# A bidirectional gated recurrence: both scan directions in one masked product per level

**Profiler page.** One profiled execution on the slowest core, in us unless ns is written; L12 is line 12 of the kernel. 1 busy time (PEld: TensorE's weight loads), 2 busy tenths in 40 slices (PEclk: granted clock), 3 DMA queues, 4 the chain that ended last, 5 costly groups with the idle time before them and its releaser, 6 DMA issues. The chain is left out here.

```text
span 4616.9 us, 55146 instructions
## 1 busy us (share of the span) xinstructions
PE 4106.9 (89%) x19374; PEld 2383.0 (52%) x19374; DVE 3093.6 (67%) x6472; ACT 1007.2 (22%) x1581; POOL 703.9 (15%) x548
## 2 busy tenths in 40 slices
PE   7999999989997779999998877998887779989998
PEld 5776775555554445544444555564454444434443
DVE  1656552577889977766663666368897978756664
ACT  2111110222335431100001154213334441000000
POOL 0000000002221112222220000001221113322220
PEclk9999999999998889999999999999998889999999
DMA  4111132229997889999992100116887889999994
GB/s 152 39 38 40 37 108 79 75 87 381 374 358 296 314 326 385 371 402 399 389 375 69 37 1 20 66 51 244 316 304 292 311 301 397 411 381 385 385 402 177
DMA packets 294118, 1104.90 MB, mean 239 GB/s; under 512 B 30960, under 2 KB 133488, under 8 KB 224880
## 3 DMA queue, kind: packets, MB, share of 16 engines
q0 software_dynamic: 74752, 539.00, 29.3%
q1 hardware_dynamic: 142512, 312.81, 19.2%
q10 hardware_dynamic: 76608, 249.86, 14.1%
HBM read 1007.18 MB, written 94.37 MB: 239 GB/s over the span
## 5 line engine op out<-in xcount | busy, mean ns | idle before, releaser
L779 POOL DMA_INDIRECT room_p<-in_uv,ga_eidx_p x512 | 686.2, 1340 | 3115.2 <-DVEq L806 1961.5
L1339 PE MATMUL ex_psF_p<-ex_vst_p,ex_gh_p 128*128 128x512 f32 x1848 | 816.1, 597 | 25.6 <-DVE ex_gh_p L1415 19.8
L805 DVE SCALAR_TENSOR_TENSOR ga_acc_p<-room_p,ga_ge_p,ga_acc_p 128x1024 f32<-128x1024 f32 x504 | 625.1, 1282 | 21.9 <-issue 1.7
L791 DVE CUSTOM_DVE_ANT_0 room_p<-room_p,hx_p 128x1024 f32<-128x1024 f32 x512 | 605.9, 1219 | 15.5 <-DMA room_p<-in_uv,ga_eidx_p 11.5
L1339 PEld LDWEIGHTS ex_psF_p<-ex_vst_p,ex_gh_p 128*128 128x128 f32 x1848 | 351.8, 192 | 456.3 <-issue 444.8
L1339 PE MATMUL ex_psF_p<-eh_ust_p,ex_gh_p 128*128 128x512 f32 x1224 | 535.2, 596 | 11.9 <-DVE ex_gh_p L1415 11.9
L899 PE MATMUL sl_psH_p<-h_hi_p,eh_uhi_p 128*128 128x384 bf16 x1056 | 352.8, 334 | 86.0 <-DVE eh_ulo_p L865 60.9
L865 DVE TENSOR_TENSOR eh_ulo_p<-eh_ust_p,eh_uhi_p 128x1024 bf16<-128x1024 f32 x256 | 311.1, 1224 | 126.5 <-ACT eh_uhi_p L858 108.8
L1339 PEld LDWEIGHTS ex_psF_p<-eh_ust_p,ex_gh_p 128*128 128x128 f32 x1224 | 233.6, 191 | 308.2 <-issue 308.1
L899 PE MATMUL sl_psH_p<-h_lo_p,eh_uhi_p 128*128 128x384 bf16 x1056 | 352.2, 334 | 0.0
L899 PE MATMUL sl_psH_p<-h_hi_p,eh_ulo_p 128*128 128x384 bf16 x1056 | 351.6, 333 | 0.0
(11 more groups left out here) (252 smaller groups left out, 5815.1 us busy)
## 6 DMA issues: line engine op xcount, KB each, us to landing
eh_ust_p<-in_uT SPq DMA_DIRECT2D x256, 512.0 KB, 8.2
ex_vst_p<-in_uv ACTq DMA_DIRECT2D x154, 512.0 KB, 8.3
eh_ust_p<-in_uv ACTq DMA_DIRECT2D x102, 512.0 KB, 8.5
gates<-gt_gs_p ACTq DMA_DIRECT2D x24, 2048.0 KB, 7.9
ex_gst_p<-gates SPq DMA_DIRECT2D x128, 384.0 KB, 16.2
hidden<-eh_ge_p ACTq DMA_DIRECT2D x204, 192.0 KB, 5.6
ex_est_p<-hidden SPq DMA_DIRECT2D x204, 192.0 KB, 16.2
rec_wst<-in_ada_w SPq DMA_DIRECT2D x48, 512.0 KB, 3.5
```

Of the source, the lines that this page charges most:

```text
L779: self.nc.gpsimd.indirect_dma_start(self.slot[s % self.RING], None, self.uv, bass.IndirectOffsetOnAxis(self.eidx[:, s:s + 1], 0)).then_inc ...
L791: nc.vector.tensor_tensor_reduce(out=row, in0=row, in1=self.hx[:, s // W, :], scale=1.0, scalar=0.0, op0=ALU.mult, op1=ALU.add, accum_out= ...
L805: nc.vector.scalar_tensor_tensor(acc[:], row, self.gw[:, s:s + 1], acc[:], op0=ALU.mult, op1=ALU.add)
L1339: last = nc.tensor.matmul(psF[:, t, x, :], gh[n % 3][:, P * t:P * t + P], vbuf[vslot[n]][:, BANK * x:BANK * x + BANK], start=(n == 0), sto ...
```

**Timings so far.**

| what | value |
|---|---|
| time, median of 3 | 4609.01 us (4603.92 to 4616.82) |
| the profiled execution: its time, its span | 4616.82 us, 4616.9 us |
| mean granted TensorE clock, span | 0.952 |
| stretch 300 to 400 us (inside the heads): PE, DVE, ACT busy | 95.23, 61.69, 14.48 us |
| one masked copy (`take`), DVE, mean | 873 ns |
| stretch over which six of the mixer's weight loads are issued, one head | 75.81 us |

**Task.**

```python
def step(S, inp):                       # one chunk; b = cumsum(log f)
    o_inter = einsum('bthk,bhkv->bthv', qc * exp(b), S)
    decay = exp(where(causal, b[:, :, None] - b[:, None, :], -inf))
    scores = einsum('btshk,bshk->bhts', qc[:, :, None] * decay, kc)
    o_intra = einsum('bhts,bshv->bthv', scores, vc)
    S_new = exp(b_end)[..., None] * S + einsum('bshk,bshv->bhkv', kc * exp(b_end[:, None] - b), vc)
    return S_new, o_inter + o_intra
...
q, f_fwd, f_bwd, i, g = split(h @ w_in, 5)      # k = sigmoid(-f), decay f = sigmoid(f), per direction
o_f, s_f = scan(q, v, fwd, s0_fwd)
o_b, s_b = scan(flip(q), flip(v), flip(bwd), s0_bwd)
y = rms_norm(o_f + flip(o_b), gn_w) * silu(g)
```

**Modification.** The two directions share one product per level: the query half of one direction and the key half of the other occupy complementary positions, so four rows (`KC`, `KD_`, `QC`, `QD`) hold operands for both, and the masks of the two directions are merged. A head has 13 steps in place of 20: 8 products, 2 transposes, and 3 others. The 20 quarters of the next head's projections are dealt out to these 13 steps by `QUARTERS`. DVE builds both directions of a level in one go (`grow`), with reads and writes that step through the tiles in three dimensions; the forget gates' complements are written by ScalarE in two strided halves.

```diff
+        TR0 = LEVELS + 1
+        UU, OO, NN = TR0 + 2, TR0 + 3, TR0 + 4
+        NB = NN + 1
+        QUARTERS = [sum((2, 2, 2, 2, 2, 2, 1, 1, 1, 1, 1, 1, 2)[:n]) for n in range(NB + 1)]
+        KC, KD_, QC, QD = range(4)
+        KF, KB, QB, QF = range(4)
+
+        def levels(s, l):
+
+            return lev0[s] if l == 0 else ring[l % 2]
+
...
                     if nxt is not None:
-                        project(nxt, n // 4, [n % 4])
+                        for f in range(QUARTERS[n], QUARTERS[n + 1]):
+                            project(nxt, f // 4, [f % 4])
                     else:
-                        while later.made < rest * (n + 1) // NB:
+                        while later.made < rest * QUARTERS[n + 1] // QUARTERS[NB]:
                             if later.made == 0:
                                 pe.wait_ge(psa_read, 5 * RH + 1)
                             later.pe(pe)
...
-                for n in range(15):
+                for n in range(LEVELS + 1):
                     piece(n)
                     pe.wait_ge(psb_read, NB * h + n + 1)
-                    pe.wait_ge(lvl, 15 * h + n + 1)
+                    pe.wait_ge(lvl, (LEVELS + 1) * h + n + 1)
                     if n == 0:
-                        tiles(0, h, ksum, zz["q"])
-                        continue
-                    d, l = divmod(n - 1, LEVELS)
-                    i = (n - 1) % 3
-                    tiles(n, h, zz[f"k{d}"] if l == 0 else kl[i], ql[i])
+                        tiles(0, s, lambda t: (ksum[:, P * t:P * t + P], zz["q"][:, P * t:P * t + P]))
+                    else:
+                        arr = levels(s, n - 1)
+                        tiles(n, s, lambda t: (arr[:, KC, P * t:P * t + P], arr[:, QC, P * t:P * t + P]))
+                done = ring[LEVELS % 2]
...
                     elif n in (FF_, FB_):
-                        nc.scalar.activation(zz[f"f{n - FF_}"][:], src, ACT.Sigmoid)
-                        nc.scalar.activation(zz[f"k{n - FF_}"][:], src, ACT.Sigmoid, scale=-1.0)
+                        nc.scalar.activation(fz[s][:, n - FF_, :], src, ACT.Sigmoid)
+                        for e in range(2):
+                            row = lev0[s][:, KC if e == n - FF_ else KD_, :]
+                            nc.scalar.activation(row.rearrange("p (b e) -> p b e", e=2)[:, :, e],
+                                                 src.rearrange("p (b e) -> p b e", e=2)[:, :, e], ACT.Sigmoid, scale=-1.0)
...
+            def grow(s, l):
+
+                h, n = 1 << (l - 1), T >> (l + 1)
+                src, dst = levels(s, l - 1), ring[l % 2]
+                prev, at = totals(s, l)
+                row = prev.shape[2]
+                for r in (KC, QC):
+                    d0, k0, q0 = r * T, r * T, (r + 1) * T
+                    o0, o1 = ((d if r == KC else 1 - d) * row + at for d in range(2))
+                    nc.vector.tensor_tensor(pieces(dst, d0, [4 * h, n], [T + 2 * h, 2], [1, h]),
+                                            pieces(src, k0, [4 * h, n], [2 * h, 2], [1, h]),
+                                            pieces(prev, o0 + 1, [4, n], [2, 2], [0, h]), ALU.mult)
+                    nc.vector.tensor_copy(pieces(dst, d0 + 2 * h, [4 * h, n], [T - 2 * h, 2], [1, h]),
+                                          pieces(src, q0 + 2 * h, [4 * h, n], [-2 * h, 2], [1, h]))
+                    nc.vector.tensor_tensor(pieces(dst, d0 + 3 * h, [4 * h, n], [T - 2 * h, 2], [1, h]),
+                                            pieces(src, k0 + 3 * h, [4 * h, n], [-2 * h, 2], [1, h]),
+                                            pieces(prev, o1 + 2, [4, n], [-2, 2], [0, h]), ALU.mult)
+                    nc.vector.tensor_copy(pieces(dst, d0 + h, [4 * h, n], [T + 2 * h, 2], [1, h]),
+                                          pieces(src, q0 + h, [4 * h, n], [2 * h, 2], [1, h]))
+
+            def whole(s):
+
+                l, h = LEVELS, P // 2
+                src, dst = (levels(s, i)[:].rearrange("p r (b e x) -> p r b e x", e=2, x=h) for i in (l - 1, l))
+                prev, at = totals(s, l)
+                pair = prev[:, :, at:at + 2 * NT].rearrange("p d (b e) -> p d b e", e=2)
+                for e in range(2):
+                    for r, d in ((KC, e), (QC, 1 - e)):
+                        other = pair[:, d, :, 1 - e].unsqueeze(2).to_broadcast([P, NT, h])
+                        nc.vector.tensor_tensor(dst[:, r + e, :, e, :], src[:, r, :, e, :], other, ALU.mult)
+                        nc.vector.tensor_copy(dst[:, r + 1 - e, :, e, :], src[:, r + 1, :, e, :])
...
                 dve.wait_ge(zsem, h + 1)
-                nc.vector.tensor_tensor(ksum[:], zz["k0"][:], zz["k1"][:], ALU.add)
+                nc.vector.tensor_tensor(ksum[:], lev0[s][:, KC, :], lev0[s][:, KD_, :], ALU.add)
                 dve.drain().then_inc(lvl, 1)
-                for n in range(1, 15):
-                    build(h, s, n)
-                    take(h, n - 1)
-                    if n == 5 and not (isinstance(h, int) and h == 0):
+                qe = zz["q"][:].rearrange("p (b e) -> p b e", e=2)
+                for d in range(2):
+                    fe = fz[s][:, d, :].rearrange("p (b e) -> p b e", e=2)
+                    for e in range(2):
+                        row = lev0[s][:, QC if e != d else QD, :].rearrange("p (b e) -> p b e", e=2)
+                        nc.vector.tensor_tensor(row[:, :, e], qe[:, :, e], fe[:, :, e], ALU.mult)
+                dve.drain().then_inc(lvl, 1)
+                take(h, s, 0)
+                for l in range(1, LEVELS):
+                    grow(s, l)
+                    dve.drain().then_inc(lvl, 1)
+                    take(h, s, l)
+                    if l == 3 and not (isinstance(h, int) and h == 0):
                         scale(h - 1)
-                    if n % LEVELS == 0:
-                        d = n // LEVELS - 1
-                        i = (n - 1) % 3
-                        grow(d, LEVELS, ql[i], qf[d], kl[i], kf[d], zz)
-                        dve.drain().then_inc(accr, 1)
-                take(h, 14)
+                whole(s)
+                dve.drain().then_inc(accr, 1)
+                take(h, s, LEVELS)
```

More of the change, by code:

```diff
@@ L224, in rec_mixer @@
         wst = sb("rec_wst", [P, 5, KD, P])
-        masks = sb("rec_masks", [P, 2 * LEVELS, P], I32)
+        masks = sb("rec_masks", [P, LEVELS, P], I32)
         gn = sb("rec_gn", [P, 1])
-        z = [{n: sb(f"rec_{n}{s}", [P, T]) for n in ("q", "g", "f0", "f1", "k0", "k1", "v")} for s in range(2)]
+        z = [{n: sb(f"rec_{n}{s}", [P, T]) for n in ("q", "g", "v")} for s in range(2)]
+        fz = [sb(f"rec_f{s}", [P, 2, T]) for s in range(2)]
+        lev0 = [sb(f"rec_lev0{s}", [P, 4, T]) for s in range(2)]
+        ring = [sb(f"rec_lev{i}", [P, 4, T]) for i in range(2)]
         ksum = sb("rec_ksum", [P, T])
[L229 to L233, removed]
+        tot = sb("rec_tot", [P, 2, 2 * T])
         acc = sb("rec_acc", [P, T])
@@ L270, in rec_mixer, with pieces @@
         inv, root = sem("rec_inv"), sem("rec_root")
-        NB = 20
-        TR0, UU, OO, NN = 15, 17, 18, 19
+        TR0 = LEVELS + 1
[6 more added lines that the diff above has]
+            return lev0[s] if l == 0 else ring[l % 2]
+        def pieces(arr, at, *dims):
+            whole = arr[:]
+            return bass.AP(whole.tensor, whole.offset + at, [whole.ap[0], *dims])
         block = ctx.enter_context(nc.Block())
@@ L320, in _ @@
                 pool.wait_ge(full, NB * h)
-                pool.wait_ge(accr, h)
+                pool.wait_ge(accr, 2 * h)
                 load(h)
@@ L355, in project, with tiles @@
                         last.then_inc(proj, 1)
[L357 to L363, removed]
+            def tiles(n, s, operands):
+                ps = psB[(n + s) % 2]
+                for t in range(NT):
+                    lhs, rhs = operands(t)
+                    last = nc.tensor.matmul(ps[:, C0 + P * t:C0 + P * t + P], lhs, rhs, start=True, stop=True)
                 last.then_inc(full, 1)
@@ L393, in head @@
                     pe.wait_ge(psb_read, NB * h + n + 1)
-                    pe.wait_ge(accr, 3 * h + d + 1)
+                    pe.wait_ge(accr, 2 * h + 1)
                     for t in range(NT):
-                        last = nc.tensor.transpose(psB[n % 2][:, C0 + P * t:C0 + P * t + P],
-                                                   kf[d][:, P * t:P * t + P], cst.ident[:])
+                        last = nc.tensor.transpose(psB[(n + s) % 2][:, C0 + P * t:C0 + P * t + P],
+                                                   done[:, (KF, KB)[d], P * t:P * t + P], cst.ident[:])
                     last.then_inc(full, 1)
@@ L405, in head @@
                         t = (0 if j == 3 else j + 1) if d == 0 else (0 if j == 3 else 4 - j)
-                        last = nc.tensor.matmul(psB[n % 2][:, BANK * d + P * j:BANK * d + P * j + P],
```

(43 more changed lines are left out.)

**Estimate beforehand.** TensorE was taken to set the pace; 62.7 us for 56 products, 10.8 us for waits between heads and 2.4 us at last steps summed to 75.9 us off 4609 us, and 4532 us was predicted, range 4510 to 4556.

**Effect.** Change in run time: -2.2%.

The kernel after takes 4506.55 us (median of 4, 4493.39 to 4513.15) where the kernel before takes 4608.88 us (median of 4): ratio 0.9776, 95% interval 0.9755 to 0.9798, 102.3 us less.

What follows compares the result with a forecast made beforehand.

Steps and rivals of the forecast that it cites:

- The products: On TensorE's path in the heads: 7 products a head fewer, 56 in all at 1.12 us, 62.7 us saved.
- The border between two heads: TensorE's wait for VectorE's sum of keys, 19.2 us in all: extra quarters hide 10.8 us, plus 2.4 us at last steps.
- a second quarter in five waits: First step of a head: one more quarter hides about 2.16 us of each of five waits, 10.8 us.
- at the last step: A second quarter ahead of a head's last step hides its 0.30 us, about 2.4 us over 8 heads.
- slow stretch: Product behind the gap, 2.50 us against 1.28 us later: a shorter gap might spare some 10 us more, not counted fully.
- its levels are hidden: VectorE's work per level, 4.4 us, stays hidden behind TensorE's 5.4 us while two quarters stand between products.
- The rival: VectorE's three-dimensional steps at 0.825 us each: a level takes 7.8 us, not 5.4; about 4667 us; chance of slower 0.04.
- a microsecond a head: Steps with one quarter (3.3 us), where VectorE lives on its lead: a microsecond or so a head may be lost before the transposes.

**Why the prediction fell short.**

The forecast was 4532 us, 4510 to 4556; the kernel takes 4506.55 us. The direction and the mechanism were right, one term of the sum was too small. In what follows a product is that of five 128x128 tiles, a quarter is one quarter of a projection of the next head, and a border is the passage from one head to the next. The mixer's end is read from the first matmul of the output projection behind it.

**The products: right.** The forecast took 1.12 us of PE's path for each of 56 products, 62.7 us. A product still takes 1.12 us of PE after the change. With the products removed but only one quarter at the first and last step of a head, as before the change, the mixer's end came 71.4 us earlier; the 8.7 us beyond 62.7 us are for the most part that run's borders. At two of them the clock did not fall, and at others it was low for less time: over the first six borders that run loses 32.6 us, reckoned as below, where the kernel before loses 39.8 us.

**The border between two heads: this term was too small, and it is the step that failed.** The forecast put it at 13.2 us (10.8 us for a second quarter in five waits, 2.4 us at the last step) and named some 10 us of slow stretch without counting them. With the quarters alone dealt anew, and all 15 products kept, the mixer ended 37.4 us earlier. From the traces: from the start of the closing product of a head (over `osq`) to the start of the next head's second product the kernel before takes 13.47 us for 6.59 us of work at full clock (1.15 for the closing product, 2.16 a quarter, 1.12 for the first product, 2.16 a quarter), the kernel after 12.69 us for 10.85 us of work (1.08, 4.32, 1.12 and 4.33: it has two more quarters there). Lost are 6.88 us and 1.84 us. At two borders, where the loop jumps, the kernel before takes 12.87 us and loses 6.28 us. So 5 x 5.04 + 2 x 4.44 = 34.1 us, with 0.30 us more at each of seven last steps 36.2 us. This is an estimate: it takes the border to the last head, where modulation rows stand in place of quarters, like the others.

Two things made the term too small:

- Two of the seven borders were left out. The wait for the sum of keys is listed five times (19.2 us); at the two borders where the loop over the heads jumps back to its start the trace names PE's gap "issue" (8.6 us in two). It lies one quarter earlier at the same border, and the quarter behind it is slow too (4.12 us, start to start 3.96 us for 2.16 us). All in all the idle time fell by 17.7 us, from 27.8 to 10.1 us, where 10.8 us were forecast.
- The clock was left out of the sum, though its price stood in the trace of before: the first product took 2.50 us for 1.28 us, and the quarter behind it 4.11 us for 2.33 us; start to start 6.23 us for 3.28 us, so 2.95 us a border. The granted clock there is 0.50 to 0.54, which is the lower of its two levels (1.2 GHz of 2.4) and a short piece of the upper one. With 15 useless matmuls in the gap of five borders the clock stayed at 1.00, and the mixer ended 15.2 us earlier (5 x 2.95 = 14.8 us). So the clock fell because PE stood idle, and a shorter gap spared more than its own length. Over seven borders the clock makes about 18 us of the 36.2 us, by an estimate from these rows (5 x 2.85 + 2 x 1.70; the first product behind the shorter gap still takes 1.22 us for 1.12 us). The Trainium skill says in "TensorE: Matmul & The Clock Gate", Part 1, that throttled is the default state and activity releases it. These traces agree in kind: 0.50 behind a gap of 3.73 us, 1.00 behind one of 1.57 us. But with the products removed and one quarter at the first and last step, the clock was 1.00 behind two of the gaps of 3.73 us.

**VectorE: its levels are hidden, as forecast; at the border it sets the pace.** The rival, that three-dimensional steps make VectorE the pacer, fell: multiplies take 481 to 483 ns against 485 ns, but for the first level, at 768 to 779 ns, where VectorE has time: it still waits 51.4 us in all for products. The forecast allowed for a microsecond a head that might be lost before the transposes. No wait of PE shows it there; behind them PE's wait for VectorE grew from 4.5 to 5.8 us in all. What the forecast did not look into is why PE waits for the sum of keys: VectorE makes it only after a reciprocal of 4.15 us for the head just finished. From the closing product to the next head's first product it takes 7.21 us before, with one quarter between them, and 7.14 us after, with two. So a quarter put there takes 2.16 us off the gap (3.73 to 1.57 us). Whether the sum could be made ahead of the reciprocal was not tried.

**The main cause of the 103.0 us:** 62.7 us are the 56 products that PE no longer makes, 36.2 us the borders, where a second quarter shortens PE's idle time from 3.73 to 1.57 us and thereby keeps the clock up. Of the remaining 4.1 us, 1.3 us are the last head's products, which take 1.31 us each start to start between modulation rows (646.45 to 647.76), and 0.4 us the shorter wait for the weights of the output projection. The rest was not taken apart.

**Left open.** In the kernel before PE stood 4.31 us at the loop's jump ("issue"); with the quarters alone dealt anew it was 1.17 and 1.39 us, and after the change nothing of it is left, also with one quarter at the first and last step. What makes it was not tried. Nor was it settled why a gap of 3.73 us was followed by the low clock at some borders and not at others.

**What to carry to other kernels.**

When work is taken from the engine that sets the pace, look at how the rest is dealt out again: here that was worth a third of the gain, and it could have been had without the change. Price a gap of TensorE by what the matmuls behind it cost, start to start, not by the gap alone, and count every gap in the same place whatever name the trace gives its end. Look, too, at what the engine waited for does meanwhile: here it was at work on the head before. A short filler of useless matmuls tells cheaply whether a slow stretch is the clock.

**What was not expected of the hardware.**

- TensorE with 15 added matmuls in each of five gaps was 15.2 us faster to the mixer's end.
- With the products removed and one quarter at the first and last step, the same gap of 3.73 us left the clock low (first product 2.50 us), low in part (1.92 us) or up (1.38 us) within one execution.
- The multiplies of the first level, whose innermost runs are one element long and jump between rows, took 768 to 779 ns for 320 elements a partition, against 481 to 483 ns in the later levels. Single elements alone do not cost it: the first level of the kernel before also takes every second element, within one row, at 486 ns. So the jump at every element is the likelier cause; it was not tried by itself.
